# Building the first half's gate matrix during the second half's combining

### What does this kernel compute?

```python
def hybrid_layer(...):
    ...
    x = x + (g_a * y_a + g_b * y_b + g_c * y_c) @ w_out
    hf = rms_norm(x, norm_ffn).reshape(b * seq, d)
    x = x + peer_ffn(hf, peer_w_query, peer_keys1, peer_keys2, peer_u, peer_v).reshape(b, seq, d)
    x = x + jax.nn.sigmoid(rms_norm(x, ple_norm) @ ple_w_gate) * (pe @ ple_w)
    return x

def peer_ffn(xf, w_query, keys1, keys2, expert_u, expert_v):
    ...
        top_s, pos = lax.top_k(cand_s, PEER_TOPK)
        idx = jnp.take_along_axis(cand_i, pos, axis=-1)
        gate = jax.nn.softmax(top_s.astype(jnp.float32), axis=-1).astype(xt.dtype)
        act = jax.nn.gelu(jnp.einsum('td,thkd->thk', xt, expert_u[idx]))
        return jnp.einsum('thk,thkd->td', gate * act, expert_v[idx])
```

### What does the change do?

The 64 quads move ahead: they stand right after the first half's eighth head has been chosen, with one item of the second half's combining after every fifth quad. To leave 12 such items for that, only one item stands beside each head's choosing (before, heads 2 to 7 had two). The quads' buffers `left` and `right` move from `gain` and `shared`, which the combining uses, to the buffers of the v rows, and GpSimd's first v gathers wait for the last quad. After the second half's first head come all 12 pairs of "pre", then the loop from chunk 0: 64 pairs of "values" over chunks 0 to 49, where before it was chunks 8 to 57. The closing steps (add, embed) move from chunk 58 to chunk 50. The gain for the embedding is loaded into `gain` once the norm has used it.

```diff
--- before.py
+++ after.py
@@ -1317,11 +1317,9 @@
 DENSE = 4
 PAIRS_ALL = KEYS // 2
 AHEAD = 12
-EARLY = 6
 STORE_T = 32
 QUADS = HALF_T // 4
-HOT_CHUNKS = 8
-DENSE_END = 58
+DENSE_END = 50
 
 
 def tail_order():
@@ -1338,15 +1336,19 @@
         if head + 1 < PEER_HEADS:
             order.append(("query", 0, head + 1))
         order.append(("score", 0, head))
-        order += [("choose", head, part) for part in (0, 1)]
+        order += [("choose", head, part) for part in range(4)]
         order.append(next(second))
-        order += [("choose", head, part) for part in (2, 3)]
-        if head >= 2:
+    order.append(("slots",))
+    for q in range(QUADS):
+        order.append(("hot", q))
+        if q % 5 == 4:
             order.append(next(second))
     order += list(second)
-    order += [("norm", 1), ("query", 1, 0), ("query", 1, 1), ("score", 1, 0)]
+    order += [("hot", QUADS), ("norm", 1), ("query", 1, 0), ("query", 1, 1), ("score", 1, 0)]
     order += [("choose", PEER_HEADS, part) for part in range(4)]
-    order += [("score", 1, 1), ("slots",)]
+    order += [("score", 1, 1)]
+    for p in range(AHEAD):
+        order.append(("pre", p))
     beside = {}
     for head in range(2, PEER_HEADS):
         at = HEAD_CHUNKS * (head - 1)
@@ -1359,20 +1361,9 @@
             out.append(("choose", PEER_HEADS + c // HEAD_CHUNKS + 1, c % HEAD_CHUNKS))
         return out
 
-    pairs = 0
-    for q in range(QUADS):
-        order.append(("hot", q))
-        if q % (QUADS // HOT_CHUNKS) == QUADS // HOT_CHUNKS - 1:
-            order += chunk(q // (QUADS // HOT_CHUNKS))
-        if q % 10 == 9 and pairs < EARLY:
-            order.append(("pre", pairs))
-            pairs += 1
-    order.append(("hot", QUADS))
-    for p in range(pairs, AHEAD):
-        order.append(("pre", p))
     done = 0
-    for c in range(HOT_CHUNKS, CHUNKS + 2):
-        goal = min(PAIRS_ALL, -(-(c - HOT_CHUNKS + 1) * PAIRS_ALL // (DENSE_END - HOT_CHUNKS)))
+    for c in range(CHUNKS + 2):
+        goal = min(PAIRS_ALL, -(-(c + 1) * PAIRS_ALL // DENSE_END))
         for p in range(done, goal):
             if p + AHEAD <= PAIRS_ALL:
                 order.append(("pre", p + AHEAD))
@@ -1439,8 +1430,8 @@
         ple_h = flat[:, 2 * D:4 * D].rearrange("p (t d) -> p t d", t=2)
         ple_hT = comb
         act_pair = [shared[:, k, :] for k in range(AHEAD)]
-        left = [a.rearrange("p (t n) -> p t n", t=4) for a in (gain[:, 0:512], gain[:, 512:1024], shared[:, 6, :], shared[:, 7, :])]
-        right = [shared[:, 8 + k, :].rearrange("p (t n) -> p t n", t=4) for k in range(4)]
+        left = [vr[:, k, 0:512].rearrange("p (t n) -> p t n", t=4) for k in range(4)]
+        right = [vr[:, k, 512:1024].rearrange("p (t n) -> p t n", t=4) for k in range(4)]
         pT = m.bT[:, 0:2, :]
         w_ple = [a[:, :, :].rearrange("p k n -> p (k n)") for a in (m.aT, m.sT)]
         pre_w = [a.rearrange("p k n -> p (k n)").rearrange("p (k c) -> p k c", k=KD)
@@ -1682,7 +1673,7 @@
                     sp.dma_start(v_tile[:, e % DENSE, :], io.peer_v[layer, e * P:(e + 1) * P, :]).then_inc(v_in[e % DENSE], 16)
 
             def add():
-                sp.wait_ge(s.hot_filled, QUADS)
+                sp.wait_ge(s.h_ready, NT)
                 sp.dma_start(gain[:, :], io.ple_norm[bass.ds(layer, 1), :].partition_broadcast(P).rearrange("p l d -> p (l d)")).then_inc(s.p_in, 16)
                 sp.wait_ge(s.pre_done, KEYS)
                 sp.dma_start(pT, weight(io.p, layer, 0, 2, 0, T)).then_inc(s.p_in, 16)
@@ -1774,8 +1765,6 @@
                 act.wait_ge(s.pre_done, 2 * p + 2)
                 if p >= AHEAD:
                     act.wait_ge(s.v_done, 2 * (p - AHEAD) + 2)
-                elif p >= EARLY:
-                    act.wait_ge(s.hot_filled, QUADS)
                 f(act_pair[p % AHEAD], m.banks[2 + p % 2][:, :], ACT.Gelu_apprx_tanh).then_inc(s.pre_read, 1)
 
             def embed(half):
@@ -2007,6 +1996,7 @@
 
             for n in range(RINGS):
                 fetch(n, s.u_free, u, tables[0], m.u_landed)
+            pool.wait_ge(s.hot_filled, QUADS)
             for n in range(RINGS):
                 fetch(n, s.v_free, vr, tables[1], m.v_landed)
             for c in range(CHUNKS + 1):
```

### Where does the old version spend its time?

How to read it: one execution, slowest core, us unless ns; L and a number is a source line. 1 busy time by engine, 2 the same in 40 slices (tenths; PEclk the granted TensorE clock), 3 DMA queues, 4 the chain that set the end, 5 groups by cost and what they waited for, 6 DMA issues and landing times. The chain is left out here.

```text
span 4565.5 us, 43792 instructions
## 1 busy us (share of the span) xinstructions
PE 3872.6 (85%) x15856; PEld 2859.6 (63%) x15856; DVE 2737.9 (60%) x5544; ACT 848.9 (19%) x1691; POOL 1676.2 (37%) x1552
## 2 busy tenths in 40 slices
PE   8789999857999998883697899998579999988836
PEld 7447888756666665641584478887567666665415
DVE  4865217488456656667658651274975566565775
ACT  2252212143000000000222522121330000000001
POOL 6512000034255454457375120000433454454563
PEclk9789999978999999996897999999789999999968
DMA  3011344368899999899520113443788999998995
GB/s 95 28 34 31 94 127 127 129 227 306 318 355 370 366 371 349 329 369 395 203 76 28 37 38 98 128 129 113 256 306 319 352 370 356 379 344 330 367 381 216
DMA packets 470406, 1055.44 MB, mean 231 GB/s; under 512 B 42032, under 2 KB 267952, under 8 KB 467888
## 3 DMA queue, kind: packets, MB, share of 16 engines
q0 software_dynamic: 147456, 536.94, 31.7%
q1 hardware_dynamic: 319888, 480.06, 30.5%
q10 hardware_dynamic: 2848, 35.65, 1.9%
HBM read 1016.88 MB, written 35.65 MB: 231 GB/s over the span
## 5 line engine op out<-in xcount | busy, mean ns | idle before, releaser
L2003 POOL DMA_INDIRECT u_rows<-in_peer_u,idx_all x512 | 703.1, 1373 | 2060.5 <-DVE act_u L1912 1004.4
L1610 PE MATMUL bank<-v_tile,shared 128*128 128x512 f32 x2048 | 918.7, 603 | 54.3 <-DVE shared L1954 48.9
L1610 PEld LDWEIGHTS bank<-v_tile,shared 128*128 128x128 f32 x2048 | 395.3, 194 | 516.3 <-issue 445.0
L1924 DVE SCALAR_TENSOR_TENSOR x<-v_rows,act_w,x 128x1024 f32<-128x1024 f32 x512 | 657.7, 1284 | 82.3 <-DMA v_rows<-in_peer_v,idx_all 42.4
L2003 POOL DMA_INDIRECT v_rows<-in_peer_v,idx_all x512 | 587.5, 1148 | 169.4 <-issue 153.9
L1912 DVE CUSTOM_DVE_ANT_0 u_rows<-u_rows,h 128x1024 f32<-128x1024 f32 x512 | 599.1, 1223 | 19.5 <-DMA u_rows<-in_peer_u,idx_all 19.0
L1954 DVE TENSOR_TENSOR shared<-shared,gates 128x512 f32<-128x512 f32 x128 | 86.8, 690 | 705.6 <-DMA gates<-dense_gates 703.2
L1598 PE MATMUL bank<-hT,bT 128*128 128x256 f32 x2048 | 454.4, 380 | 4.6 <-ACT shared L1779 4.6
L1598 PEld LDWEIGHTS bank<-hT,bT 128*128 128x128 f32 x2048 | 389.5, 191 | 78.8 <-issue 22.0
L1501 PE MATMUL bank<-hT,ring 128*128 128x256 f32 x1536 | 340.4, 383 | 14.4 <-PEq L150 14.4
L1598 PE MATMUL bank<-hT,aT 128*128 128x256 f32 x1024 | 266.0, 419 | 95.3 <-ACT shared L1779 94.7
(11 more groups left out here) (364 smaller groups left out, 5374.5 us busy)
## 6 DMA issues: line engine op xcount, KB each, us to landing
v_tile<-in_peer_v SPq DMA_DIRECT2D x256, 512.0 KB, 7.7
ring<-in_w_in SPq DMA_DIRECT2D x76, 1024.0 KB, 5.4
bT<-in_peer_ut SPq DMA_DIRECT2D x128, 512.0 KB, 7.1
ring<-in_peer_w_query SPq DMA_DIRECT2D x32, 1024.0 KB, 5.4
aT<-in_peer_ut SPq DMA_DIRECT2D x64, 512.0 KB, 7.1
sT<-in_peer_ut SPq DMA_DIRECT2D x64, 512.0 KB, 7.0
gates<-dense_gates SPq DMA_DIRECT2D x64, 512.0 KB, 14.6
ring<-in_w_abv SPq DMA_DIRECT2D x16, 1024.0 KB, 5.0
```

The lines of the kernel that those rows point to most:

```text
L1610: ins = mm(acc[t][part][:, :], act_pair[p % AHEAD][:, at:at + P], v_tile[:, e % DENSE, part * 512:part * 512 + 512], start=(e == 0), stop= ...
L1924: stt(out=m.x[:, 2 + t, :], in0=vr[:, n % RINGS, :], scalar=act_w[:, p % 4, i:i + 1], in1=m.x[:, 2 + t, :], op0=ALU.mult, op1=ALU.add).the ...
L2003: nc.gpsimd.indirect_dma_start(out=rows[:, n % RINGS, :], out_offset=None, in_=table, in_offset=bass.IndirectOffsetOnAxis(ap=idx_all[:, t, ...
```

### What were the times without the change?

| what | value |
|---|---|
| median of 3 runs | 4561.26 us (4558.53 to 4562.1) |
| the profiled execution's own time | 4567.29 us |
| its span | 4565.5 us |
| TensorE (PE) busy | 3872.6 us, 85% |
| VectorE (DVE) busy | 2737.9 us, 60% |
| GpSimd (POOL) busy | 1676.2 us, 37% |
| ScalarE (ACT) busy | 848.9 us, 19% |
| HBM traffic over the span | 231 GB/s mean |

### What was expected?

It took TensorE to limit the choosing, VectorE the quads' stage, and TensorE with nearly full DMA the loop. Per layer -52 + 8 + 100 = +56 us, taken as +47, gave +94 for two layers: 4655 us, range 4590 to 4705.

### Faster or slower?

The kernel now needs 3.3% more time.

The changed kernel takes 4709.52 us (median of 4 runs, 4706.28 to 4713.21) against 4561.66 us before; the ratio is 1.0326, with a 95% interval of 1.0308 to 1.0344. That is 148 us slower, where 94 were forecast with a range up to 4705 us.

A forecast was written before the change was run, and what follows sets the result against it.

The forecast's parts named there:

- TensorE is the limit beside the choosing, VectorE beside the quads with chunks: Stages before the loop: TensorE busy 189.00 of 202 us while the first half chooses, VectorE 177.00 of 190 beside quads.
- The second half's norm comes 108 us later: Combining: 64 quads at 1.45 us take 93 us, plus waits at 12 items and for the eighth head: norm 108 us later.
- "Values" starts 52 us earlier: Ahead of the loop: 190 us stage removed, less 108 for the norm and 30 for six more "pre" pairs.
- The loop keeps its pace; one more query costs 8 us: Loop: still 64 pairs over 50 chunks, at the pace of 937 us from chunk 8 to 56; one more query adds 8.
- Eight chunks behind the loop cost 100 us: Behind the loop: gathers bind each chunk at 13.8 us, about 12.2 beside the embedding's work; eight more cost about 100 us.
- The sum of +56 a layer, taken as +47 for overlap: Per layer: -52 + 8 + 100 = +56 us at most, taken as +47 because some waits should overlap.
- The strongest way to the other side: Quads fill gaps at 80 us, loop 870 to 900, last chunks 11 each: 24 us less per layer, 4513 us; faster: 0.09.

### Why was the prediction right in its direction and short in its size?

The main cause: the change moved two kinds of work to places where they cost more than it gained. A chunk is four gathered rows of u and four of v, a quad the gates of four tokens. Chunks 0 to 7, which had run beside the quads, were pushed behind the loop of "values" products: with those eight put back ahead of the loop, beside the "pre" pairs, the kernel took 4602.4 us instead of 4709.5, 107.1 less. And the quads were cut into the combining in a way that made engines wait for one another: with the old order of choosing and combining and the 64 quads in one block behind it, it took 4622.3 us, 87.3 less. With both it took 4529.8 us, 0.7% less than the kernel before. These two orders are thus the whole loss of 148 us; what is left of the change does not cost time.

Point by point:

- *TensorE is the limit beside the choosing, VectorE beside the quads with chunks.* It held for the old order: there TensorE was busy 216.7 of 233 us, and a block of quads ran at VectorE's 1.45 us a quad, 93 us for 64. It did not hold for the order of the change, with one item of combining beside each head's choosing: TensorE was busy only 134.8 of 167 us and VectorE 129.6, each waiting for the other.
- *The second half's norm comes 108 us later.* This step failed: it came 136.2 us later, counted from the first half's norm (136.6 in layer two), 28 us more a layer. The term counted 93 us of quads and a wait of 1.3 us on ScalarE at each of 12 items. The block of quads cost 95.7 us, so what was mis-sized is the cutting of the quads into the combining: about 15 us forecast, 40.5 measured. Only the six "gate" items cost 1.3 us. VectorE's list also stops at an "out" or "mix" item until TensorE has finished it, and has no quad ready then: TensorE waited 2.35 us behind an "out" and 4.47 us behind a "mix". Two earlier "mix" items, beside the choosing, held TensorE 27.7 us because VectorE reached them behind a whole head's choosing. And TensorE's own work grew by 10 us as its granted clock fell to 0.90 and 0.93.
- *"Values" starts 52 us earlier.* It started 30 us earlier in layer one (1144.9 instead of 1175.1 us). The part of it that lies behind the second half's norm was nearly right: 160 us less forecast, 165.7 measured. The miss is the step above, less these 6 us.
- *The loop keeps its pace; one more query costs 8 us.* The pace held, the 8 us did not come: 935.8 us against 936.5, and 940.1 against 939.8 in layer two.
- *Eight chunks behind the loop cost 100 us.* Measured 98.8 and 105.6. With the old order of choosing, combining and quads, and only the chunks and the quads' buffers moved, the kernel took 65.7 us more than before, since the stage of the quads shrank from 190 to 122 us and the end grew by 106.3 and 102.3.
- *The sum of +56 a layer, taken as +47 for overlap.* The cut had no row behind it. The layers came out at +67.8 and +75.1. Per layer the 28 us of the norm and the 9 of this cut were missing; the 6 us behind the norm and the 8 of the query went the other way, which left some 25 us a layer, 54 for the whole.
- *The strongest way to the other side* was a cost of 80 us for the quads, a loop of 870 to 900 us and last chunks of 11 us. The first two did not come (136 and 936 us). The third came in part: the seven chunks from 56 on took 11.2 us each, the six before them 15.0 with the embedding's work beside them, and the whole end still grew by 98.8.

That the loop does not run at TensorE's own pace (864.65 of 936 us busy) goes with a DMA share of 0.97 at 359 GB/s. With the 64 pairs spread over 58 chunks instead of 50, so that eight more chunks' gathers lay in it, it grew by 62 us at 0.99 and 372 GB/s, and the kernel took 4616.1 us: a chunk costs 7.7 us in the loop and 13 behind it. Beside the "pre" pairs it adds 5 us to that stretch (41 us for eight), and 6 to 7 with what the loop then grew by (13.4 us in layer one; 45.4 and 0.8 us in layer two). That DMA traffic and not VectorE's added work sets the 7.7 us is likely and was not shown apart. The Trainium skill, "DMA: Bandwidth & Descriptors", section "Bandwidth", puts the ceiling of the path into on-chip memory at about 435 GB/s and the limit of memory for one core at about 358, each core's share when both cores of the domain stream. This kernel runs on one core; the measured 372 over a loop of 998 us lies above the second and below the first, so by this trace 358 does not bind a core that runs alone.

### What carries over to other kernels?

When work is moved to an earlier stage, look at what ran beside it: here the stage that was taken out gave 166 us back, but its quads cost 96 elsewhere even in one block, and its gathers about 100 at the end. A list that all engines follow in one order makes every engine stop at an item whose input another has yet to finish; before a chain with few buffers is cut into such a list, count for each kind of item what the slower engine can have ready when it ends. And fill a stretch in which one engine alone is busy (the "pre" pairs, VectorE idle for 66.5 us) before adding to the end.

### What did the runs show of the hardware that was not expected?

The granted clock is a cost of interleaving that no sum of durations has. The same choosing, combining and quads kept TensorE busy 301.9 us when cut into each other, with a mean granted clock of 0.90 and 0.93, and 291.9 us in two blocks at 0.98. Two sets of eight like products of a "mix" item in the kernel after, and the windows on them, show it; the first stands behind a wait of 11.25 us, the second behind steady work:

```profile
745.59 3.78 PE L1492 MATMUL bank<-sT,ring 128*128 128x256 f32 x8 [11.25 <-DVE shared L1807]
...
887.20 1.89 PE L1492 MATMUL bank<-sT,ring 128*128 128x256 f32 x8
```

```profile
745.60:749.10 3.50, 3.50 (x8) 2.85 (x9) 0.53 (x1) 0.00 (x0) 0.00 (x0) 0.50 0.00 0
880.40:889.00 8.60, 8.60 (x41) 7.30 (x39) 1.38 (x2) 0.60 (x1) 0.00 (x0) 1.00 0.17 73
```

The granted clock is 0.50, the 1.2 GHz level, in the first and 1.00, the 2.4 GHz level, in the second, and the products take twice as long in the first. The quads' 128-column products took 275 ns in the median, at the 2.4 GHz level, and 582 ns at most in layer one, at the 1.2 GHz level. The Trainium skill, "TensorE: Matmul & The Clock Gate", section "What's actually happening", says that the gate passes half or all of the pulses by how busy TensorE has lately been; by that rule, the traces agree.
